# Stacking branch A's four-token blocks on all 128 rows, and reordering its seam

**Profile.** How to read it: one execution, slowest core, us unless ns; L and a number is a source line. 1 busy time by engine, 2 the same in 40 slices (tenths; PEclk the granted TensorE clock), 3 DMA queues, 4 the chain that set the end, 5 groups by cost and what they waited for, 6 DMA issues and landing times.

```text
span 1879.1 us, 39356 instructions
## 1 busy us (share of the span) xinstructions
PE 1856.8 (99%) x16526; PEld 1795.2 (96%) x16526; DVE 1243.0 (66%) x2224; ACT 902.2 (48%) x1328; POOL 428.6 (23%) x719
## 2 busy tenths in 40 slices
PE   7999999999999999999999999999999999999998
PEld 6999999999999999999999999999999999999986
DVE  7654569877677676766788888885556555544544
ACT  6533345554554444545656656663333333433433
POOL 5677878678800000000000000001000000000000
PEclk9999999999999999999999999999999999999999
DMA  6877775655555454536445555555554554655542
GB/s 245 303 277 255 238 249 194 193 168 174 187 198 185 155 194 146 201 128 219 159 159 168 160 181 172 169 165 197 195 168 160 193 166 135 210 191 168 190 180 84
DMA packets 93088, 351.37 MB, mean 187 GB/s; under 512 B 12128, under 2 KB 12272, under 8 KB 88176
## 3 DMA queue, kind: packets, MB, share of 16 engines
q1 hardware_dynamic: 76608, 279.48, 44.5%
q0 software_dynamic: 11696, 48.76, 7.4%
q10 hardware_dynamic: 4608, 20.62, 3.1%
HBM read 321.90 MB, written 26.92 MB: 186 GB/s over the span
## 4 chain that ended last, share of the span: by engine, by line
PE 97%; DVE 1%; DMA 1%; ACT 1%; issue 0%; SPq 0%; POOL 0%; DVEq 0%; ACTq 0%
PE ps L1833 96%; DMA raw<-in_w 0%; DMA out_hg_p<-h_Sp 0%; PE ps L2167 0%; PE ps L2028 0%; DVE o_y L1169 0%; PE ps L2061 0%; SPq L392 0%; ACT L660 0%; ACT w_hi L660 0%; DVE w_lo L1163 0%; DVE h_S L1169 0%; DVE norm L1208 0%; DVE norm L1166 0%; PE ps L2029 0%
## 5 line engine op out<-in xcount | busy, mean ns | idle before, releaser
L1833 PE MATMUL ps<-h_hi,w_hi 128*128 128x288 f32 x2944 | 878.0, 299 | 3.6 <-ACT h_hi L660 3.5
L1833 PE MATMUL ps<-h_hi,w_lo 128*128 128x288 f32 x2944 | 866.6, 295 | 0.0
L1833 PE MATMUL ps<-h_lo,w_hi 128*128 128x288 f32 x2944 | 861.5, 294 | 0.0
L1163 DVE TENSOR_TENSOR w_lo<-raw,w_hi 128x1024 fp32r<-128x1024 f32 x496 | 618.5, 1258 | 299.4 <-ACT w_hi L660 296.2
L660 ACT ACTIVATE w_hi<-raw 128x1024 fp32r<-128x1024 f32 x496 | 520.4, 1056 | 468.1 <-PE ps L1833 422.6
L1833 PEld LDWEIGHTS ps<-h_hi,w_hi 128*128 128x128 f32 x2944 | 552.2, 188 | 10.1 <-issue 7.2
L1833 PEld LDWEIGHTS ps<-h_hi,w_lo 128*128 128x128 f32 x2944 | 552.6, 188 | 1.3
L1833 PEld LDWEIGHTS ps<-h_lo,w_hi 128*128 128x128 f32 x2944 | 552.4, 188 | 0.5 <-DVE h_lo L1163 0.5
L1833 PE MATMUL ps<-br_hi,w_hi 128*128 128x288 f32 x640 | 193.1, 302 | 0.0
L1833 PE MATMUL ps<-br_hi,w_lo 128*128 128x288 f32 x640 | 189.6, 296 | 0.0
L1833 PE MATMUL ps<-br_lo,w_hi 128*128 128x288 f32 x640 | 189.0, 295 | 0.0
(11 more groups left out here) (401 smaller groups left out, 2255.0 us busy)
## 6 DMA issues: line engine op xcount, KB each, us to landing
raw<-in_w SPq DMA_DIRECT2D x496, 512.0 KB, 4.2
w_out<-in_w SPq DMA_DIRECT2D x24, 512.0 KB, 5.3
w_scratch<-st_wide POOLq DMA_DIRECT2D x72, 128.0 KB, 3.8
a_w<-w_scratch POOLq DMA_DIRECT2D x8, 1152.0 KB, 8.1
acc<-in_kc ACTq DMA_DIRECT2D x8, 1024.0 KB, 8.0
vc<-in_vc ACTq DMA_DIRECT2D x8, 1024.0 KB, 5.9
c_S<-in_gla POOLq DMA_DIRECT2D x4, 1024.0 KB, 7.6
out_gla_s<-c_S POOLq DMA_DIRECT2D x4, 1024.0 KB, 5.1
```

The source lines that it names most:

```text
L1163: return dve.tensor_tensor(out, a, b, ALU.subtract)
L1833: return pe.matmul(out, a, b, start=start, stop=stop)
```

**Timings so far.**

| | before |
|---|---|
| median of 3 runs | 1880.53 us (1879.13 to 1881.89) |
| the profiled execution's own time | 1880.86 us |
| its span in the trace | 1879.1 us |
| TensorE (PE) busy | 1856.8 us, 99% |
| VectorE (DVE) busy | 1243.0 us, 66% |
| ScalarE (ACT) busy | 902.2 us, 48% |
| GpSimd (POOL) busy | 428.6 us, 23% |
| DMA packets | 93088, 351.37 MB; under 512 B: 12128 |
| granted TensorE clock, mean | 0.997 |

**Reference program.**

```python
def s5_branch(u, h0_re, h0_im, lam_re, lam_im, log_dt, b_re, b_im, c_re, c_im, d_skip, w_glu):
    ug = uf.reshape(n, t, S5_GROUPS, S5_GROUP)
    ar, ai = mag * jnp.cos(li * dt), mag * jnp.sin(li * dt)
    ...
    xr = jnp.einsum("ntgh,gph->ntgp", ug, bbr)
    xi = jnp.einsum("ntgh,gph->ntgp", ug, bbi)
    ...                       # the old state enters at token 0
    _, _, hr, hi = lax.associative_scan(combine, (are, aim, xr, xi), axis=1)
    y = jnp.einsum("gop,ntgp->ntgo", c_re, hr) - jnp.einsum("gop,ntgp->ntgo", c_im, hi)
    y = y.reshape(n, t, BRANCH_W) + d_skip.astype(F32) * uf
    z = jax.nn.gelu(y)
    return z * jax.nn.sigmoid(z @ w_glu), hr[:, -1], hi[:, -1]
...
branches = stack([oa * silu(a_g), ob * silu(b_g), oc * silu(c_g), od * silu(d_g), oe * silu(e_g)])
pb = einsum("ntcw,cwd->ntcd", branches, w_branch)
merged = sum over c of sigmoid(h @ w_merge) * pb
x = x + rmsnorm(merged @ w_out)
```

**Patch.** The inputs of a stage are written once more, stacked: row 32n + c of a_us holds channel c of a group of 32 at one position of each block, and the identity times strided columns of a_u puts them there (stacked()). The input weights are stored and loaded in the matching order (b_scratch), so that an input sum is one product over 128 rows, made on four strips of 32 output columns. The taps go through DRAM (tap_scratch) into a_T, four positions over one another, and a tap product also runs over 128 rows. ScalarE copies the inputs before prepare's last products, a_us after them, and the old states (old_states) in a step of their own. GpSimd issues the first tables and the second stage's weights before it waits for the last stores of branch B's states, and then clears a_H and a_T. VectorE's decay moves behind two conversions of weight units in branch E. a_u and a_H have one buffer each, not two.

```diff
@@ -321,7 +323,9 @@
         o_st.close()
 
 
-        w_scratch = nc.dram_tensor("w_scratch", (WT, P, 9, 2, P), F32, kind="Internal").ap()
+        b_scratch = nc.dram_tensor("b_scratch", (P, 2, 4 * WT, BLK, 32), F32, kind="Internal").ap()
+        w_scratch = nc.dram_tensor("w_scratch", (WT, P, BLK + 1, 2, P), F32, kind="Internal").ap()
+        tap_scratch = nc.dram_tensor("tap_scratch", (WT, P, BLK, 32), F32, kind="Internal").ap()
         tab_scratch = nc.dram_tensor("tab_scratch", (P, 3, 32, BLOCKS), F32, kind="Internal").ap()
 
         ps = ctx.enter_context(nc.psum_tensor("ps", [P, 8, 512], F32))
@@ -383,6 +387,26 @@
 
         def heads_before(i, nv):
             return (i, i * 2) if nv == 2 else (i + 4, i + 8)
+
+        def of_inputs(w):
+
+            return w[:, 0:2 * BLK * P].rearrange("p (k a n c) -> p k a n c", k=2, a=4, n=BLK)
+
+        def of_outputs(w):
+
+            return w[:, 2 * BLK * P:].rearrange("p (n k c) -> p n k c", n=BLK + 1, k=2)
+
+        def w_in(i):
+
+            return of_inputs(a_w[i % 2][:])
+
+        def w_to(i):
+
+            return of_outputs(a_w[i % 2][:])
+
+        def stacked():
+
+            return ps[:, 7, P:P + T].rearrange("p (a q) -> p a q", q=COLS)
 
         block = ctx.enter_context(nc.Block())
 
@@ -522,8 +546,11 @@
                     link(tt(ALU.mult, wide.rearrange("p s (h c) -> p s h c", h=2),
                             src[:, k].unsqueeze(2).to_broadcast([P, 8, 2, 16]),
                             in_half[:, k if minus else 0].unsqueeze(1).unsqueeze(3).to_broadcast([P, 8, 2, 16])))
-                    load(w_scratch[2 * q:2 * q + 2, :, n, k].rearrange("i p c -> p i c"),
-                         wide.rearrange("p (i a) c -> p i (a c)", i=2), f"w_kept{slot}")
+                    if n < BLK:
+                        load(b_scratch[:, k, 8 * q:8 * q + 8, n], wide, f"w_kept{slot}")
+                    else:
+                        load(w_scratch[2 * q:2 * q + 2, :, n - BLK, k].rearrange("i p c -> p i c"),
+                             wide.rearrange("p (i a) c -> p i (a c)", i=2), f"w_kept{slot}")
 
             for q in range(4):
                 own = slice(8 * q, 8 * q + 8)
@@ -604,7 +631,8 @@
             pool.wait_ge(S("g_stored"), 4 * 32)
 
             def weights_of(i):
-                load(a_w[i % 2][:], w_scratch[i], f"a_w{i % 2}")
+                load(of_inputs(a_w[i % 2][:]), b_scratch[:, :, 4 * i:4 * i + 4], f"a_w{i % 2}")
+                load(of_outputs(a_w[i % 2][:]), w_scratch[i], f"a_w{i % 2}")
 
             def tables_of(i):
                 load(a_tab[:, i % 2], tab_scratch[:, :, 4 * i:4 * i + 4], f"a_tab{i % 2}")
@@ -622,20 +650,36 @@
                 load(t["out_hg_s"][i], S0[:], "g_stored")
                 pool.wait_ge(S("g_Sp"), i + 5)
                 load(t["out_hg_p"][i], Sp[:], "g_stored")
-            pool.wait_ge(S("g_stored"), 12 * 32)
 
 
             pool.wait_ge(S("g_lo"), 16)
             tables_of(0)
-            pool.memset(a_H[:, :, :, :, 0:1], 0.0).then_inc(S("cleared"), 1)
             weights_of(1)
+            pool.wait_ge(S("g_stored"), 12 * 32)
+            pool.memset(a_H[:, :, :, 0:1], 0.0).then_inc(S("cleared"), 1)
+            pool.memset(a_T[:], 0.0).then_inc(S("cleared"), 1)
             tables_of(1)
-            for i in range(2, WT):
-                pool.wait_ge(S("a_H_ready"), i - 1)
-                pool.wait_ge(S("a_h0_placed"), i - 1)
-                tables_of(i)
-                pool.wait_ge(S("a_y_done"), i - 1)
-                weights_of(i)
+            pool.wait_ge(S("cleared"), 3)
+
+            def stack_taps(i):
+
+                pool.wait_ge(S("a_K"), i + 1)
+                load(tap_scratch[i], a_K[:], "a_K_kept")
+                pool.wait_ge(S("a_K_kept"), 16 * (i + 1))
+                if i:
+                    pool.wait_ge(S("a_y_done"), i)
+                for n in range(BLK):
+                    load(a_T[32 * n:32 * n + 32, :, BLK - 1 - n:BLK],
+                         tap_scratch[i, :, 0:n + 1].rearrange("(a c) m e -> c a m e", a=4), "a_T")
+
+            for i in range(WT):
+                stack_taps(i)
+                if i + 2 < WT:
+                    pool.wait_ge(S("a_H_ready"), i + 1)
+                    pool.wait_ge(S("a_h0_placed"), i + 1)
+                    tables_of(i + 2)
+                    pool.wait_ge(S("a_y_done"), i + 1)
+                    weights_of(i + 2)
             pool.wait_ge(S("a_z_lo"), WT)
             load(t["out_s5"], a_last[:], "a_stored")
 
@@ -1035,17 +1079,19 @@
 
             def inputs_of(i):
                 wait_block(act, "ax", i)
-                if i >= 2:
-                    act.wait_ge(S("a_y_done"), i - 1)
-                f(a_ud[:, i % 2], out_of(("ax", i)), ACT.Copy, frees(("ax", i)))
+                f(a_u.rearrange("p q j -> p (q j)"), out_of(("ax", i)), ACT.Copy, frees(("ax", i)))
 
             def weights_of(i):
 
                 act.wait_ge(S("a_prep"), i + 1)
                 for half in range(2):
-                    f(a_B[:, 2 * half:2 * half + 2], ps[:, 4 + half].rearrange("p (n k s) -> p n k s", n=2, k=2), ACT.Copy, "a_B")
+                    f(a_B[:, 2 * half:2 * half + 2], ps[:, 4 + half].rearrange("p (a k s) -> p a k s", a=2, k=2), ACT.Copy, "a_B")
+                f(a_us, stacked(), ACT.Copy, "a_B")
+
+            def old_states(i):
+
                 act.wait_ge(S(f"a_tab{i % 2}"), 32 * (i // 2 + 1))
-                f(a_H[:, i % 2, :, :, BLOCKS:COLS], a_h0[:, i % 2], ACT.Copy, "a_h0_placed")
+                f(a_H[:, :, :, BLOCKS:COLS], a_h0[:, i % 2], ACT.Copy, "a_h0_placed")
 
             def outputs_of(i):
                 act.wait_ge(S("a_y_done"), i + 1)
@@ -1063,13 +1109,14 @@
                 f(z_hi[:, i:i + 1, :], a_th.unsqueeze(1), ACT.Copy, "a_z_hi", scale=0.5)
 
             upto(UNIT["ax", 0] + 3)
-            act.wait_ge(S("g_lo"), 16)
+            inputs_of(0)
             upto(UNIT["ax", 0] + 4)
-            inputs_of(0)
-            act.wait_ge(S("cleared"), 2)
             weights_of(0)
             upto(UNIT["gB", 0] + 4)
+            act.wait_ge(S("g_lo"), 16)
             gate("B", 0)
+            act.wait_ge(S("cleared"), 2)
+            old_states(0)
             for i in range(WT):
                 v0 = UNIT["bB", 2 * i]
                 upto(v0 + 6)
@@ -1081,9 +1128,11 @@
                 upto(v0 + 9)
                 soft(i)
                 if i < WT - 1:
+                    upto(v0 + 10)
+                    inputs_of(i + 1)
                     upto(v0 + 11)
-                    inputs_of(i + 1)
                     weights_of(i + 1)
+                    old_states(i + 1)
                     high_inputs(i)
                     upto(v0 + 13)
                     gate("B", 2 * i + 2)
@@ -1343,8 +1392,8 @@
                     gated(2 * i + 2)
                     upto(END["eg", 2 * i + 3] + 2)
                     gated(2 * i + 3)
+                    upto(END["eg", 2 * i + 3] + 4)
                     decay(i)
-                    upto(END["eg", 2 * i + 3] + 4)
                 else:
                     upto(END["gE", 2])
                     dve.wait_ge(S("d_params"), 48)
@@ -1679,6 +1728,8 @@
                 if i == 0:
                     dve.tensor_reduce(diagonal, ident[:].rearrange("p (a c) -> p c a", c=32), AX.X, ALU.add)
                     link(dve.tensor_reduce(in_pair, in_group[:].rearrange("p (a h) -> p h a", h=2), AX.X, ALU.add))
+                if i:
+                    dve.wait_ge(S("a_K_kept"), 16 * i)
                 raw_taps = ps[:, 7, 0:P].rearrange("p (n h c) -> p n h c", n=4, h=2)
                 link(mul(a_K[:].rearrange("p n (h c) -> p n h c", h=2), raw_taps,
                          in_pair.unsqueeze(1).unsqueeze(3).to_broadcast([P, 4, 2, 16])))
@@ -1712,8 +1763,8 @@
                 before, last = slice(0, BLOCKS - 1), slice(BLOCKS - 1, BLOCKS)
                 sub(a_last[:, 0, own, 0:1], a_t1[:, 0, :, last], a_t2[:, 1, :, last])
                 add(a_last[:, 1, own, 0:1], a_t1[:, 1, :, last], a_t2[:, 0, :, last])
-                sub(a_H[:, b, 0, :, 1:BLOCKS], a_t1[:, 0, :, before], a_t2[:, 1, :, before])
-                sg(add(a_H[:, b, 1, :, 1:BLOCKS], a_t1[:, 1, :, before], a_t2[:, 0, :, before]), "a_H_ready")
+                sub(a_H[:, 0, :, 1:BLOCKS], a_t1[:, 0, :, before], a_t2[:, 1, :, before])
+                sg(add(a_H[:, 1, :, 1:BLOCKS], a_t1[:, 1, :, before], a_t2[:, 0, :, before]), "a_H_ready")
                 dve.wait_ge(S("a_H_ready"), i + 1)
 
             def inner(i):
@@ -2153,7 +2204,7 @@
 
             def prepare(i):
 
-                pe.wait_ge(S(f"a_w{i % 2}"), 16 * (i // 2 + 1))
+                pe.wait_ge(S(f"a_w{i % 2}"), 32 * (i // 2 + 1))
                 if i == 0:
                     pe.wait_ge(S("g_rstd"), 12)
                     pe.wait_ge(S("g_new"), 12)
@@ -2161,48 +2212,48 @@
                 else:
                     pe.wait_ge(S("a_S_used"), i)
                     pe.wait_ge(S("a_K"), i)
```

(50 more changed lines are left out.)

**After the run.** Faster: a run takes 0.65% less time than it did.

| | before | after |
|---|---|---|
| median of 6 runs | 1880.34 us (1879.13 to 1881.94) | 1867.79 us (1866.92 to 1869.76) |
| ratio after to before | | 0.9935, 95% interval 0.9925 to 0.9945 |
| the profiled execution's own time | 1880.86 us | 1867.81 us |
| its span | 1879.1 us | 1866.1 us |
| PE busy | 1856.8 us | 1846.4 us |

The account below looks back on a forecast made before the run. TensorE was taken to bound the kernel. Input sums, taps and stacking net 1.6 us a stage, 13 us in eight, and the seam 5.5: 1880.5 - 13 - 5.5 = 1862 us, range 1856 to 1871.

Parts of the forecast that it names:

- That TensorE's own stream and its rare pauses are all that counts: Whole kernel: TensorE is 97% of the chain of waits, so only shortening its stream or idle moments moves the end.
- Input sums, 1.1 us a stage less: Eight A-B stages: 64 input-sum products go from 2.0 us to 0.9 us as 128-row products on 32-column strips.
- Taps, 1.0 us a stage less: Eight A-B stages: 32 tap products go from 1.5 us to about 0.5 in the form of the a_H products.
- Stacking, 0.5 us a stage more: Eight A-B stages: 32 new stacking products of the same form as those on a_H add 0.5 us.
- The seam, 5.5 us less: C-B seam: issuing the copy to levels before the clearing wait saves 2.3 us waiting and about 3 us at low clock.
- Moving VectorE's decay behind two conversions of weight units, zero to 1 us: VectorE's decay: the move was counted as a gain of zero to 1 us.
- New costs beside the path: Taps via DRAM (some 20 us available), early 128-byte weight stores, inputs' copy mostly covered by 0.8 us of transposes: off the path.
- The way by which the change was to cost 30 us: First 340 us: small-piece stores take DMA engines from the weight stream, TensorE starves some 30 us, 1892 us; slower 0.04.

**Why the forecast of 1862 us was only partly right.**

The main cause of the 12.6 us is branch A's products on TensorE: 8.6 us, as 1.08 us in each of eight stages (38.90 us a stage became 37.82). The second is the seam ahead of the first of these stages, 5.2 us. That stage was reached 0.8 us later; together 13.0 us, as the spans of the two profiled executions differ. Counts of products below are the trace's, which shows each float32 product of branch A as two.

- **That TensorE's own stream and its rare pauses are all that counts** held. GpSimd's busy time rose by 34 us and the DMA packets by 2435, and TensorE, with 96% of the chain of waits, shows no wait for either. It did reach the first stage 0.8 us later, and whether the stores and loads have a part in that was not separated.
- **Input sums, 1.1 us a stage less**: right, 2.26 us became 1.13. The old form, 32 rows in and 128 columns out, is not slow mainly for its strided operand: with that operand made contiguous the old form still took 1.95 us, and the old kernel 1876.5 us instead of 1881.1. Nor is the use of all 128 rows enough: with full-width products on the stacked operand the sums took 1.71 us and the kernel 1871.8 us. Most of the gain needs the strips on top of the stacking; strips without stacking were not run. A product of 128 columns by 72 moving columns came every 107 ns, four on strips of 32 columns in 71 ns. The Trainium skill, "TensorE: Matmul & The Clock Gate", section "LDWEIGHTS (loading the stationary operand)", says that a weight load's time goes with its columns, not its rows, and gives columns / 1.2 in ns. By that rule 128 columns would take 107 ns, an estimate; the spacing of the full-width products agrees with it, though no run told loading from streaming. The other two spacings do not follow from it product by product: a product of 32 rows by 128 columns came every 30 ns (1.95 us / 64, contiguous), and one on a strip of 32 columns every 18 ns, where the rule gives 27 for 32 columns, again an estimate. They would fit if loads into different strips overlapped, which no run here separates.
- **Taps, 1.0 us a stage less**: right, 1.49 us became 0.52.
- **Stacking, 0.5 us a stage more**: this is the step that failed. It was priced from products of the same shape that read contiguous elements; the stacking products read every fourth, and they added 1.05 us. With the inputs written position by position they took 0.61 us from their start to the start of what follows instead of 1.16, and the kernel 1863.9 us, 3.9 less than the change as made. The forecast's terms add up to 18.5 us and the spans differ by 13.0. Of these 5.5 us too much, about 4.4 are the stacking (0.55 us in each of eight stages), 0.8 the late arrival and 0.3 the seam. The Trainium skill, "SBUF — State Buffer", section "Door 1: The DMA port swizzle", says that consecutive reads within a 16-byte line are full speed and that each new line pays; four floats are 16 bytes, so every element lay on a new line. The trace agrees in that the stride costs: 36 ns a product with it (1.16 us / 32), 19 without (0.61 / 32). No run tried another stride, so the 16 bytes themselves are not shown.
- **The seam, 5.5 us less**: right in its mechanism, 5.2 us. TensorE had waited 2.3 us for a copy by ScalarE which itself waited for the clearing of a buffer that the copy did not need, and after this pause ran 4 us at a granted clock of 0.50, the lower of its two levels (1.2 GHz), and 4 more at 0.75 in the mean. With only ScalarE's order changed in the old kernel, the clock stayed at 1.00, the first stage took as long as the others (38.90 us), and the kernel took 1876.7 us, 4.4 less.
- **Moving VectorE's decay behind two conversions of weight units, zero to 1 us**: it cannot be told from the spread. With decay put back the changed kernel took 1869.6 us in two executions, 1.8 more. The later arrival at stage 0 by 0.8 us is within the same spread: kernels whose code is alike up to 522 us reach that place up to 1.7 us apart. Its cause stays open.
- **New costs beside the path (the taps' way through DRAM, stores in small pieces, ScalarE's copy of the inputs inside prepare)**: right. In stage 0, the tightest, the taps left for DRAM at 1286.8 us and GpSimd had issued the four loads of a_T, the stacked taps, by 1298.7 us, which landed at most 3.5 us after their issue, while the products that need them start at 1305.5 us without a wait; in stage 1 these times are 1322.8, 1327.1 and 1343.3 us. No wait of TensorE for the inputs' copy is in the trace. The way by which the change was to cost 30 us, stores in small pieces that starve TensorE early on, did not come: from 20 to 520 us TensorE waited 2.1 us for converted weights (1.2 before), and the 32 stores to b_scratch landed after a median of 4.0 us, where the stores to w_scratch took 3.8 before.

**What to carry to other kernels.**

Price a new product from a row that has not only its shape but also its operand's stride: the same product took twice its turn when its moving floats lay four apart, and letting the copy that feeds it write in the reading order cost TensorE nothing. Small products with few moving columns are worth bringing into the form of all rows by strips of 32 columns; all rows with full width brought about half of that gain (2.26 us became 1.71, with strips 1.13), and part of this half is the contiguous reading, which alone brought 1.95. When an engine's list holds a wait for one consumer ahead of work for another, split it: here the pause of 2.3 us cost 5.2, as the granted clock fell to 0.50 after it.

**What the hardware showed that was not expected.**

The moving operand's stride cost the narrow form far more than the old one: 32 stacking products gained 0.55 us from contiguous reading, 64 old input sums only 0.31 us (2.26 to 1.95). On the output side no cost of a stride shows: the 64 products on a_H write every fourth element of ps in 1.12 us (from 1381.66 to 1382.78 us), and the 64 input sums, of the same shape but writing 72 elements side by side, take 1.13 us.
